# Half of a unit's probabilities weighted on ScalarE, memory keys between the first scores, weighted values two units at a time

**Trace summary.** One profiled execution on the slowest core, in us unless ns is written; L12 is line 12 of the kernel. 1 busy time (PEld: TensorE's weight loads), 2 busy tenths in 40 slices (PEclk: granted clock), 3 DMA queues, 4 the chain that ended last, 5 costly groups with the idle time before them and its releaser, 6 DMA issues.

```text
span 1496.0 us, 21243 instructions
## 1 busy us (share of the span) xinstructions
PE 1473.7 (99%) x7766; PEld 1237.3 (83%) x7766; DVE 561.1 (38%) x944; ACT 608.6 (41%) x1225; POOL 668.7 (45%) x530
## 2 busy tenths in 40 slices
PE   8999999999999999999999999999999999999998
PEld 7889888888898888888888867788888888888886
DVE  2753784744561011100114488664443011101014
ACT  3345664354343233322224388635433333323221
POOL 5542224342574444454456525543153444454442
PEclk9999999999999999999999999999999999999999
DMA  9331113321353333332233512333133333332232
GB/s 243 98 95 60 37 47 124 102 87 42 100 167 92 100 97 98 91 101 97 99 113 114 150 54 82 129 100 99 36 104 105 103 95 95 91 105 96 94 99 91
DMA packets 115713, 147.04 MB, mean 98 GB/s; under 512 B 20534, under 2 KB 74160, under 8 KB 115632
## 3 DMA queue, kind: packets, MB, share of 16 engines
q1 hardware_dynamic: 115312, 145.87, 32.1%
q0 software_dynamic: 320, 0.08, 0.0%
HBM read 143.80 MB, written 2.10 MB: 98 GB/s over the span
## 4 chain that ended last, share of the span: by engine, by line
PE 91%; ACT 3%; DVE 3%; issue 1%; POOL 1%; DMA 0%; SPq 0%; DVEq 0%; ACTq 0%
PE ps L659 82%; PE ps L664 4%; PE ps L898 1%; PE ps L853 1%; POOL w_lo L622 1%; DVE h L1776 1%; DMA x_res<-in_x 0%; PE ps L817 0%; DVE h L1750 0%; PE ps L849 0%; ACT w_hi L1094 0%; PE ps L950 0%; DVE ib L1767 0%; DVE y_lo L1466 0%; DVE h L1783 0%
## 5 line engine op out<-in xcount | busy, mean ns | idle before, releaser
L622 POOL TENSOR_TENSOR w_lo<-w_raw,w_hi 128x512 fp32r<-128x512 f32 (+2 forms) x468 | 603.0, 1298 | 798.3 <-ACT w_hi L1094 796.7
L1094 ACT ACTIVATE w_hi<-w_raw 128x512 fp32r<-128x512 f32 (+2 forms) x468 | 280.4, 614 | 540.5 <-PE ps L659 521.5
L659 PE MATMUL ps<-fm_hi,w_hi 128*128 128x512 f32 (+1 forms) x1112 | 421.6, 379 | 4.2 <-POOL w_lo L622 2.5
L659 PE MATMUL ps<-fm_lo,w_hi 128*128 128x512 f32 (+1 forms) x1112 | 419.2, 377 | 0.0
L659 PE MATMUL ps<-fm_hi,w_lo 128*128 128x512 f32 (+1 forms) x1112 | 419.1, 377 | 0.0
L659 PEld LDWEIGHTS ps<-fm_hi,w_hi 128*128 128x128 f32 x1112 | 209.2, 188 | 45.6 <-POOL w_lo L622 3.9
L659 PEld LDWEIGHTS ps<-fm_hi,w_lo 128*128 128x128 f32 x1112 | 209.2, 188 | 38.9
L659 PEld LDWEIGHTS ps<-fm_lo,w_hi 128*128 128x128 f32 x1112 | 209.2, 188 | 38.2 <-issue 0.5
L1914 DVE TENSOR_TENSOR gf<-silu,ps 128x512 f32<-128x512 f32 x44 | 28.3, 684 | 414.7 <-ACT silu L1433 397.6
L1658 DVE SCALAR_TENSOR_TENSOR x_res<-x_res,ps 128x512 f32<-128x512 f32 x48 | 31.4, 685 | 273.5 <-PE ps L659 188.2
L659 PE MATMUL ps<-w_hi,g_hi 128*128 128x512 f32 x288 | 112.0, 389 | 0.0
(11 more groups left out here) (279 smaller groups left out, 2168.7 us busy)
## 6 DMA issues: line engine op xcount, KB each, us to landing
w_raw<-in_f_w_up SPq DMA_DIRECT2D x352, 128.0 KB, 2.1
w_raw<-in_f_w_down SPq DMA_DIRECT2D x88, 256.0 KB, 2.6
w_raw<-in_x_wkv SPq DMA_DIRECT2D x48, 256.0 KB, 3.1
w_raw<-in_o_w_in SPq DMA_DIRECT2D x40, 256.0 KB, 2.6
w_raw<-in_x_wq SPq DMA_DIRECT2D x32, 256.0 KB, 2.7
w_raw<-in_x_wo SPq DMA_DIRECT2D x32, 256.0 KB, 2.8
w_raw<-in_e_w_in SPq DMA_DIRECT2D x24, 256.0 KB, 3.2
w_raw<-in_o_w_out SPq DMA_DIRECT2D x20, 256.0 KB, 2.7
```

Of the source, the lines that this page charges most:

```text
L622: nc.gpsimd.tensor_tensor(lo[:, :n], w_raw[:, c % RING, :n], hi[:, :n].bitcast(F32), ALU.subtract).then_inc(w_split, 1)
L659: last = nc.tensor.matmul(outp, lhsT, rhs, start=(clear and k == 0 and n == 0), stop=(k == steps - 1 and n == 2), skip_group_check=True)
L1094: nc.scalar.activation(w_pair(c)[0][:, :n], w_raw[:, s, :n], ACT.Copy).then_inc(w_rounded, 1)
```

**Old kernel.**

| quantity | value |
|---|---|
| median of 3 runs | 1497.58 us (1496.54 to 1499.34) |
| profiled execution, its own time | 1497.81 us |
| its span | 1496.0 us |
| PE busy in the span | 1473.7 us (99%) |
| DVE, ACT, POOL busy in the span | 561.1, 608.6, 668.7 us |
| 138.0 to 150.0 us: PE, DVE, ACT busy | 10.30, 6.32, 10.75 us, granted clock 0.93 |
| 188.0 to 203.0 us: PE, DVE, ACT busy | 14.79, 12.23, 9.51 us, granted clock 1.00 |
| 218.0 to 248.5 us: PE, DVE, ACT busy | 30.35, 21.33, 17.03 us, granted clock 1.00 |
| granted clock 146.8 to 148.7, 148.7 to 150.1, 150.1 to 152.0 us | 0.91, 0.50, 0.56 |
| VectorE weighting a half unit in block 2 (128x384), one instruction | 620 ns |
| ScalarE copying a transposed half (128x384) | 493 ns |

**Reference program.**

```python
s = jnp.einsum('bqgrd,bngd->bgrqn', qb, kc).astype(jnp.float32) * scale
p_c = masked_softmax(s, cmp_end[None, :] <= t[:, None])
o_c = jnp.einsum('bgrqn,bngd->bqgrd', p_c.astype(qb.dtype), vc)
...
return gb[..., 0:1] * o_c + gb[..., 1:2] * o_s + gb[..., 2:3] * o_w
```

**Modification.** ScalarE multiplies the second half of each unit's probabilities (selected and window branches) by its weight; VectorE keeps the first half, and both halves of the compressed branch. Of the product `k0_1`, three of eight steps move from before the scores of unit 0 to between those of units 0 and 1; the transposition for the compressed keys moves ahead with them; VectorE weights unit 0 ahead of the row maximum of unit 1, and ScalarE exponentiates unit 0 before it copies `k0_1` out. The weighted values of a query block's first unit stand alone, those of the others follow each other in pairs.

```diff
--- before.py
+++ after.py
@@ -201,12 +201,26 @@
     return 1 if UNITS[u][1] == "cmp" else UNITS[u][0] + 1
 
 
+def weighted_by(u):
+
+
+    halves = [(2, 0) if b == "cmp" else (1, 1) for _, b, _, _ in UNITS[:u + 1]]
+    return sum(d for d, _ in halves), sum(s for _, s in halves)
+
+
 def last_unit(qb):
 
     return sum(q <= qb for q, _, _, _ in UNITS) - 1
 
 
 assert all(len(unit_blocks(u)) in (2, 6, 8) for u in range(len(UNITS)))
+
+
+def weighed_after(u):
+
+
+    first = last_unit(UNITS[u][0] - 1) + 1
+    return [u] if u == first else [u - 1, u] if (u - first) % 2 == 0 else []
 
 
 def hybrid_trunk(nc, a, out):
@@ -364,7 +378,8 @@
         kc_ready = sem("kc_ready")
         scored, maxed, exped, turned = sem("scored"), sem("maxed"), sem("exped"), sem("turned")
         vc_cleared = sem("vc_cleared")
-        weighted, copied_d, copied_a = sem("weighted"), sem("copied_d"), sem("copied_a")
+        weights_ready, weighted_d, weighted_a = sem("weights_ready"), sem("weighted_d"), sem("weighted_a")
+        copied_d, copied_a = sem("copied_d"), sem("copied_a")
         pv_done, o_hi_ready, o_ready = sem("pv_done"), sem("o_hi_ready"), sem("o_ready")
 
         kv_hi_ready, kv_ready = sem("kv_hi_ready"), sem("kv_ready")
@@ -819,13 +834,13 @@
             for t in range(TT):
                 last = turn(ps[:, b0 + 2, t * GATES:(t + 1) * GATES], gateT[:, t * P:(t + 1) * P], GATES)
             last.then_inc(filled, 1)
-            product("k0_1", mem, MEM, True, chunks=(0, KT - 1))
+            product("k0_1", mem, MEM, True, chunks=(0, KT // 2))
             b0 = begin("tkc")
             pe.wait_ge(kcdup_ready, 1)
             for g in range(KV_HEADS):
                 last = turn(ps[:, b0 + g, 0:NCMP], kc_dup[:, g, :, :].rearrange("p a d -> p (a d)"), NCMP)
             last.then_inc(filled, 1)
-            product("k0_1", mem, MEM, True, chunks=(KT - 1, KT))
+            product("k0_1", mem, MEM, True, chunks=(KT // 2, KT // 2 + 1))
 
 
 
@@ -858,7 +873,13 @@
                 blocks = unit_blocks(u)
                 m = len(blocks) // 2
                 for j in (0, 1):
-                    pe.wait_ge(weighted, 2 * u + j + 1)
+                    d, s = weighted_by(u)
+                    if UNITS[u][1] == "cmp":
+                        pe.wait_ge(weighted_d, d - 1 + j)
+                    elif j:
+                        pe.wait_ge(weighted_a, s)
+                    else:
+                        pe.wait_ge(weighted_d, d)
                     if u:
                         pe.wait_ge(copied_a if j else copied_d, u)
                     for jj, (r, kb) in enumerate(blocks[j * m:(j + 1) * m]):
@@ -912,10 +933,11 @@
                 last.then_inc(w_used, 1)
 
             scores(0)
+            product("k0_1", mem, MEM, True, chunks=(KT // 2 + 1, KT))
             scores(1)
-            evacuated("k0_1")
             pe.wait_ge(exped, 1)
             scores(2)
+            evacuated("k0_1")
             for u in range(len(UNITS)):
                 turn_probs(u)
                 if u + 3 < len(UNITS):
@@ -926,7 +948,8 @@
                 if u == len(UNITS) - 1:
                     evacuated("mix")
                     product("eout0", fm, SEQ, False, chunks=(0, 1), begun=True)
-                weigh(u)
+                for v in weighed_after(u):
+                    weigh(v)
 
             def eout0_ready(k):
                 if k == 4:
@@ -1179,7 +1202,6 @@
             group_filled(act, "tkc")
             for g in range(KV_HEADS):
                 nc.scalar.activation(kcT[:, g, :], bank("tkc", g)[:, 0:NCMP], ACT.Copy).then_inc(kc_ready, 1)
-            keys_evac(0, 1)
 
             def exps(u):
                 qb, b, h0, heads = UNITS[u]
@@ -1198,6 +1220,17 @@
                 nc.scalar.activation(probsT[:, u % 2, m:2 * m, :].rearrange("p b q -> p (b q)"), ps[:, 5, 0:m * P],
                                      ACT.Copy).then_inc(copied_a, 1)
 
+            def weigh_half(u):
+
+                if UNITS[u][1] == "cmp":
+                    return
+                heads = UNITS[u][3]
+                act.wait_ge(weights_ready, u + 1)
+                for r in range(heads // 2, heads):
+                    p = probs_of(u, r)
+                    last = nc.scalar.activation(p, p, ACT.Copy, scale=weight[:, u % 2, r:r + 1])
+                last.then_inc(weighted_a, 1)
+
             def values_filled(n):
                 group_filled(act, f"fv_{n}")
                 nc.scalar.activation(v_mem[:, :, FILL * n:FILL * (n + 1)], ps[:, 7, :].rearrange("p (m c) -> p m c", c=FILL),
@@ -1208,11 +1241,14 @@
                 nc.scalar.activation(fm_hi[:, 4:8, qb * P:(qb + 1) * P], quarter(ps[:, 6, :]), ACT.Copy).then_inc(o_hi_ready, 1)
 
             exps(0)
+            keys_evac(0, 1)
             exps(1)
             for u in range(len(UNITS)):
                 if UNITS[u][1] == "cmp" and u:
                     output_hi(UNITS[u][0] - 1)
                 turned_copy(u)
+                if u + 1 < len(UNITS):
+                    weigh_half(u + 1)
                 for n in range(filled_until(u - 2) // KT, filled_until(u - 1) // KT):
                     values_filled(n)
                 round_weights(CHUNK0["fv_0"] + filled_until(u + 1) + (2 if u == len(UNITS) - 2 else 1))
@@ -1610,20 +1646,21 @@
                 wt = weight[:, u % 2, 0:heads]
                 settle(nc.vector.reciprocal(wt, rowsum[:, u % 2, 0:heads]))
                 gt = gates[:, qb, h0 * 3:(h0 + heads) * 3].rearrange("p (r c) -> p r c", c=3)[:, :, GATE_OF[b]]
-                settle(nc.vector.tensor_tensor(wt, wt, gt, ALU.mult))
                 if b == "cmp":
-                    settle(nc.vector.tensor_scalar(wt, wt, consts[:, C_ROWOK + qb:C_ROWOK + qb + 1], None, ALU.mult))
-                for j in (0, 1):
-                    mine = range(j * heads // 2, (j + 1) * heads // 2)
-                    if b == "cmp":
-                        p = probs[:, u % 2, 32 * mine[0]:32 * (mine[-1] + 1)].rearrange("p (r n) -> p r n", n=32)[:, :, 0:NCMP]
-                        w = weight[:, u % 2, mine[0]:mine[-1] + 1].unsqueeze(2).to_broadcast([P, heads // 2, NCMP])
-                        last = nc.vector.tensor_tensor(p, p, w, ALU.mult)
-                    else:
-                        for r in mine:
-                            p = probs_of(u, r)
-                            last = nc.vector.tensor_scalar(p, p, weight[:, u % 2, r:r + 1], None, ALU.mult)
-                    last.then_inc(weighted, 1)
+                    settle(nc.vector.tensor_tensor(wt, wt, gt, ALU.mult))
+                    nc.vector.tensor_scalar(wt, wt, consts[:, C_ROWOK + qb:C_ROWOK + qb + 1], None, ALU.mult).then_inc(weights_ready, 1)
+                    dve.wait_ge(weights_ready, u + 1)
+                    for r0 in (0, GROUP):
+                        p = probs[:, u % 2, 32 * r0:32 * (r0 + GROUP)].rearrange("p (r n) -> p r n", n=32)[:, :, 0:NCMP]
+                        w = weight[:, u % 2, r0:r0 + GROUP].unsqueeze(2).to_broadcast([P, GROUP, NCMP])
+                        nc.vector.tensor_tensor(p, p, w, ALU.mult).then_inc(weighted_d, 1)
+                else:
+                    nc.vector.tensor_tensor(wt, wt, gt, ALU.mult).then_inc(weights_ready, 1)
+                    dve.wait_ge(weights_ready, u + 1)
+                    for r in range(heads // 2):
+                        p = probs_of(u, r)
+                        last = nc.vector.tensor_scalar(p, p, weight[:, u % 2, r:r + 1], None, ALU.mult)
+                    last.then_inc(weighted_d, 1)
 
             def turned_half(u):
                 m = len(unit_blocks(u)) // 2
@@ -1637,8 +1674,8 @@
                 low_part(fm_lo[:, 4:8, cols], quarter(ps[:, 6, :]), fm_hi[:, 4:8, cols], o_ready)
 
             row_max(0)
+            weigh_probs(0)
             row_max(1)
-            weigh_probs(0)
             row_max(2)
             for u in range(len(UNITS)):
                 turned_half(u)
```

**Forecast.** The prediction took TensorE to bound the kernel. It summed -2.9 (seams) - 0.8 (clock) + 0.3 (late key copy) + 0.2 (new waits) = -3.2 us, forecasting 1494.4 us, range 1492.6 to 1497.0.

**Effect.** The kernel now needs 0.65% more time.

The changed kernel takes 1507.43 us (median of 4 runs, 1505.71 to 1509.39), the kernel before 1498.34 us in the same comparison. The ratio is 1.0065, 95% interval 1.0054 to 1.0077: slower by 9.1 us between the medians, where 1494.4 us had been forecast. The profiled execution took 1505.71 us with a span of 1503.9 us.

What follows compares the result with a forecast made beforehand.

Steps and rivals of the forecast that it cites:

- 0.2 us of new waits in the iterations without weighted values: Next transposition comes 1 us sooner; its 1.9 to 2.3 us chain against 2.2 to 2.9 us of TensorE work: +0.2 us.
- The saving by fewer switches to and from the weighted values: TensorE's seams around weighted values: 0.26 us per visit, pairing cuts 26 visits to 15, so 2.9 us go.
- The start: TensorE's first pause (0.92 us) vanishes, the second (0.78 us) grows by as much; unit 3's scores again near 146.5 us.
- The 0.3 us for a late copy of the compressed keys: At the start, the compressed keys are copied late, losing about 0.3 us.
- The gain of 0.8 us from a vanished stretch at half clock: After the start's pauses, some 3.4 us at half clock cost 1.7 us; gone in perhaps half the cases, worth 0.8 us.
- The rival that was named: ScalarE delivers its half late in all 11 short iterations, 0.6 us each beyond pairs' saving: 1501 us; slower outcomes 0.05.
- The claim that neither weighting engine is the limit: In query block 2 TensorE is busy 14.79 of 15.00 us, so relief of VectorE alone buys little.

**Why the prediction was wrong.**

**The main cause.** The change is slower because the scores wait for ScalarE's exponentials: 9.3 us of such waits against 1.7 us before, in a kernel that is 9.1 us slower. Two parts make them together. Weighting half of a unit's probabilities on ScalarE stands in its queue ahead of the exponentials, and doing the weighted values two units at a time takes the weighted values out of 11 of TensorE's 26 iterations (one per unit: transposition, scores of a later unit, steps of the memory values, weighted values), where they were part of what TensorE did while ScalarE worked. With ScalarE's weighting alone the kernel took 1500.61 us, with the pairs alone 1498.76, with both and the old start 1506.85, beside 1497.72 us of the kernel before. With the weighting that ScalarE did in those 11 iterations given back to VectorE, the waits for exponentials fell to 2.4 us (1.8 of them at the start, before any such iteration) and the time to 1501.11 us. With all of it kept and TensorE's steps of the memory values put ahead of the scores, they fell to 5.7 us and the time to 1503.48 us.

**The step that failed: 0.2 us of new waits in the iterations without weighted values.** The prediction set the chain that feeds the next transposition (copy, reciprocal, gate, half the weighting, 1.9 to 2.3 us) against 2.2 to 2.9 us of TensorE's work. That chain did hold: in the profile of the changed kernel no transposition waits for a weighted half. But a second wait comes right after the transposition: the next scores write PSUM banks that the exponentials of the unit two before must have read. That release goes through ScalarE's whole queue, copy, weighting, rounding and exponentials, 2.57 us in query block 2 where TensorE was done 0.42 us sooner, and 4.2 us in blocks 0 and 1, where single waits reach 1.5 and 1.9 us. The prediction priced one consumer of ScalarE's queue and left out the other. In place of 0.2 us the profile has 8.3 us of new waits, 0.7 us for the copied memory values included.

**The saving by fewer switches to and from the weighted values, -2.9 us: right in size where it can be read, and not seen in any time.** In query block 2, 24 matmuls of a pair take 1.46 us and the entry 0.21 us, and a transposition straight behind the memory steps starts after 0.12 us. By those distances 11 pairs save 3.0 us. But with the pairs alone the time was 1.0007 of before (0.9998 to 1.0017). Its profile shows 1.9 us more of waits, most of them for the half that VectorE weights second; the rest of what cancelled the saving is open.

**The start: right in where the pause goes, wrong in the clock.** It was said that the moved product steps would not bring the scores of the second unit forward, and that the scores of the fourth would again begin near 146.5 us. They began at 146.56 us, before at 146.55 us, after one pause of 1.83 us in place of 0.92 and 0.78 us. The 0.3 us for a late copy of the compressed keys did not appear. The gain of 0.8 us from a vanished stretch at half clock turned into a loss in the profiled run: 6.8 us of it after, 3.4 us before, 1.7 us more. With the new start alone the time was 1.0005 of before (0.9995 to 1.0014), so the lower clock of the whole change hangs on the other two parts as well. Its 1.7 us are from one profile of each kernel and less certain than the waits; in the timed runs the mean granted clock was 0.995 to 0.996 with the whole change and 0.996 to 0.999 in 25 runs of the kernel before.

**The rival that was named** had the right engine and nearly the right place, ScalarE's single queue in the iterations without weighted values, but let ScalarE's weighted half be late for the transposition, and gave 1501 us (0.6 us in each of 11 iterations less 2.9 us saved; taken as 0.6 us beyond the saving, as it is worded, it would be 1504 us). What was late were the exponentials for the scores, and by more. All outcomes slower by over 0.2% together had been given a chance of 0.05.

**The claim that neither weighting engine is the limit** was read from TensorE's busy share over a stage. In query block 2 ScalarE was busy 9.51 of 15.00 us before and 12.09 after, never full, and still set the time at single moments.

ScalarE's instruction itself had no hidden price. It weights 128x384 in 617 ns and 128x512 in 724 ns, and the next instruction starts 0.09 us before its end. The Trainium skill, page ScalarE: Activation LUTs, section What ACT_TABLE_LOAD costs, puts an activation with one pointer operand at about 280 ns + 0.833 ns per element, an estimate of 600 and 706 ns here, and the overlap of neighbours at about 93 ns. The trace agrees with both, the lengths within 3%.

**What to carry to other kernels.**

Before work moves to an engine that looks idle, write down everything that stands behind it in that engine's queue and who waits for each piece; the wait that matters may be for a later piece than the one that moved. Removing a block of work from TensorE's loop body, even to do it a moment later, also removes cover: redo the slack of every wait in the shortened iteration, not only of the first one. Two changes that use up the same slack can cost little alone (2.9 and 1.0 us here) and 9.1 us together, so time them apart and together.

**What the runs showed of the hardware.**

The granted clock at the first units differs from execution to execution of one kernel, and the times fall into steps with it. Of 25 runs of the kernel before in one comparison, the five with a mean granted clock of 0.999 took 1495.64 to 1496.20 us, the nine with 0.998 took 1497.27 to 1497.82, the eight with 0.996 took 1498.98 to 1499.27 us, and the three with 0.997 lie in the last two steps or between them (1497.41, 1498.71, 1499.20 us). A step is 1.5 to 1.7 us, about what a 3.4 us stretch at the low level costs. In the profile with ScalarE's weighting alone no slice of 2 us from 142 to 160 us was granted less than 1.00, though TensorE paused in it as before; in the others the clock fell to half 0.8 to 2.5 us after the first pauses and stayed there for 3.4 to about 7 us. Behind a wait of 1.86 or 1.87 us near 181 us it fell once more in two profiles (ScalarE's weighting with the pairs, and memory steps ahead of the scores), while in the changed kernel, after the same wait, the granted clock from 182 to 186 us was 1.00. What decides between them was not found.

VectorE's instructions were longer where GpSimd split weights beside them. In the kernel before, weighting two pieces of 128x384 in query block 2 took 1.28 to 1.30 us in four places where a split of 0.74 us ran beside it, and 0.75 us at 198.86 us, where none did.

Exponentials and copies (after the change scaled ones too) alternate on ScalarE through the whole attention with one table load of 1283 ns at its start, before and after. The Trainium skill, page ScalarE: Activation LUTs, section Table sets: the hidden batching unit, says that cheap functions such as copy are in every set; the trace agrees.
